# Products of the identity that nobody reads, placed in TensorE's longest waits in a decoder layer on eight cores

**Trace summary.** How to read it: one execution, slowest core, us unless ns; L and a number is a source line. 1 busy time by engine, 2 the same in 40 slices (tenths; PEclk the granted TensorE clock), 3 DMA queues, 4 the chain that set the end, 5 groups by cost and what they waited for, 6 DMA issues and landing times.

```text
span 550.2 us, 11750 instructions; the slowest of 8 cores (547.0 to 550.2 us)
## 1 busy us (share of the span) xinstructions
PE 502.4 (91%) x3224; PEld 245.2 (45%) x3224; DVE 356.1 (65%) x990; ACT 337.1 (61%) x578; POOL 158.8 (29%) x257
## 2 busy tenths in 40 slices
PE   1788798898999999999999999999999999998874
PEld 1344363443454444544454445444454445443331
DVE  2341743567656876688557855687668857776685
ACT  4152615677567767776677756786678755685522
POOL 3630610223313421234223431342123412332131
PEclk9999979799999999999999999999999999998999
DMA  7999994341654444445542574344434342222234
GB/s 184 155 244 214 220 228 100 97 128 43 172 103 114 134 135 135 116 135 136 134 134 61 123 175 104 97 136 134 135 117 135 96 95 78 79 77 77 78 120 187
DMA packets 43121, 71.09 MB, mean 129 GB/s; under 512 B 27953, under 2 KB 28081, under 8 KB 42162
## 3 DMA queue, kind: packets, MB, share of 16 engines
q1 hardware_dynamic: 41042, 59.34, 38.2%
q0 software_dynamic: 2016, 11.01, 11.0%
HBM read 56.18 MB, written 16.78 MB: 133 GB/s over the span
## 4 chain that ended last, share of the span: by engine, by line
PE 71%; DVE 8%; issue 7%; ACT 5%; DMA 4%; POOL 3%; SPq 1%; DVEq 0%; POOLq 0%; ACTq 0%
PE bk L325 34%; PE bk L493 16%; PE bk L332 8%; PE bk L341 3%; PE bk L419 2%; DMA sb_gpost<-gpost 2%; DVE sb_vhat L812 2%; DVE sb_xs L770 1%; ACT sb_junk L596 1%; POOL sb_rs L1039 1%; DMA sb_xa<-x 1%; DVE sb_tO L886 1%; PE bk L462 1%; PE bk L408 1%; PE bk L471 1%
## 5 line engine op out<-in xcount | busy, mean ns | idle before, releaser
L325 PE MATMUL bk<-sb_hT,sb_win_bf 128*128 128x512 bf16 x1088 | 260.4, 385 | 4.0 <-DVE sb_hT L780 3.2
L325 PEld LDWEIGHTS bk<-sb_hT,sb_win_bf 128*128 128x128 bf16 x1088 | 101.0, 99 | 113.3 <-issue 14.1
L493 PE MATMUL bk<-sb_wout_bf,sb_yT 128*128 128x512 bf16 x512 | 121.8, 381 | 7.4 <-DVE sb_tO L886 5.5
L1047 POOL TENSOR_TENSOR sb_yT<-sb_tA,sb_gu 128x512 bf16<-128x512 f32 x32 | 50.2, 1570 | 91.8 <-DVE sb_tA L831 80.5
L493 PEld LDWEIGHTS bk<-sb_wout_bf,sb_yT 128*128 128x128 bf16 x512 | 47.2, 98 | 66.2 <-issue 15.8
L886 DVE TENSOR_TENSOR sb_tO<-bk,sb_gpost 128x512 f32<-128x512 f32 x64 | 43.9, 686 | 45.2 <-ACT sb_junk L675 43.0
L675 ACT ACTIVATE sb_junk<-bk 128x512 bf16<-128x512 f32 x64 | 38.2, 597 | 52.8 <-PE bk L493 49.6
L332 PE MATMUL bk<-sb_win_bf,sb_hT 128*128 128x512 bf16 x256 | 60.1, 380 | 0.0
L892 DVE SCALAR_TENSOR_TENSOR sb_xd<-sb_tO,sb_r,sb_xd 128x1024 f32<-128x1024 f32 x32 | 41.1, 1284 | 13.9 <-POOL sb_r L1059 10.7
L841 DVE TENSOR_TENSOR sb_E<-sb_E,sb_EBT 128x512 bf16<-128x512 f32 (+1 forms) x64 | 44.8, 741 | 0.1
L831 DVE SCALAR_TENSOR_TENSOR sb_tA<-bk,sb_vgcol,sb_biasA 128x128 f32<-128x128 f32 x128 | 36.0, 343 | 7.4 <-PE bk L431 7.4
(11 more groups left out here) (85 smaller groups left out, 586.5 us busy)
## 6 DMA issues: line engine op xcount, KB each, us to landing
sb_xd<-x SPq DMA_DIRECT2D x32, 512.0 KB, 4.1
out<-sb_xd SPq DMA_DIRECT2D x32, 512.0 KB, 2.9
sb_xa<-x SPq DMA_DIRECT2D x28, 512.0 KB, 5.0
sb_win_bf<-win POOLq DMA_DIRECT2D x4, 1024.0 KB, 27.0
sb_xa<-x POOLq DMA_DIRECT2D x4, 512.0 KB, 16.2
sb_xa<-mem SPq DMA_DIRECT2D x4, 512.0 KB, 18.5
sb_wout_bf<-wout POOLq DMA_DIRECT2D x2, 1024.0 KB, 17.3
sb_wmem_bf<-wmem POOLq DMA_DIRECT2D x1, 1024.0 KB, 23.2
```

The lines of the kernel that those rows point to most:

```text
L325: r = q.matmul(out=o[:], lhsT=win_cols(k, col, P), rhs=hT[s % 2][:, k, :], start=(k == 0), stop=(k == 7))
L493: r = q.matmul(out=o[:], lhsT=yT[n % 3][:, k, :], rhs=wout_bf[half][:, k, :], start=(k == 0), stop=(k == 7))
L1047: q.tensor_tensor(out=yT[n % 3][:, 0:4, :], in0=tA[n % 2][:].rearrange("p (g c) -> p g c", g=4), in1=gu[s % 2][:, :, t * P:(t + 1) * P], o ...
```

**Old kernel.**

- time, median of 3 runs: 551.75 us (550.69 to 552.11)
- the profiled execution's own time: 551.76 us
- its span on the slowest core (core 3): 550.2 us
- spans of the 8 cores: 547.0 to 550.2 us
- mean granted TensorE clock: 0.983 on core 3, 0.989 on the other seven

**Computes.**

```python
h = rms_norm(x, pre_norm_g)
a_u, a_v, sq, sk, sv, mq, z = split(h @ w_in)            # 1024 -> 2816 columns
y_a = chunked_spatial_gating(gelu(a_u), gelu(a_v), ...)  # 4 groups, chunks of 128
y_b = sliding_window_attention(sq, sk, sv, sinks, rel_bias)   # window 128, 4 heads of 64
mk, mv = split(rms_norm(mem, mem_norm_g) @ w_mem_kv)     # 256 memory tokens a sequence
y_c = memory_cross_attention(mq, mk, mv)                 # 4 heads of 64
y = concat(y_a, y_b, y_c) * silu(z)
out = x + rms_norm(y @ w_out, post_norm_g)
```

**Patch.** A helper `stay_busy` multiplies the identity by itself four times over (one 128x512 product into a PSUM bank that holds nothing needed), a given number of times, with no signal. It is called at seven places: ahead of and after the four first transposes (21 products), at the memory's first two transposes (12), ahead of the first memory logits (4), ahead of the third pair of memory logits (10, behind a new wait for `v_bias`), around `y_transposes` in the two steps with a second tile of logits (4 and 6 each, behind a wait for ScalarE's read of the bank), and after the first output projection of step 28 (6): 73 products in all.

```diff
     def tensor(q):
+        def stay_busy(o, count):
+            for _ in range(count):
+                q.matmul(out=o[:].rearrange("p (a b) -> p a b", a=4), lhsT=ident_bf[:],
+                         rhs=ident_bf[:].unsqueeze(1).to_broadcast([P, 4, P]), start=True, stop=True)
...
         q.wait_ge(v_ident, 1)
+        stay_busy(bk[B_D], 8)
         for ja in range(4):
             transposes(ja)
+            stay_busy(bk[B_D], (5, 3, 1, 4)[ja])
...
         project(0, G_Z[5])
+        stay_busy(bk[B_D], 10)
         transposes(8)
+        stay_busy(bk[B_D], 2)
         transposes(9)
...
         project(0, G_Z[2])
+        stay_busy(bk[B_D], 4)
         mem_logits(0, 0)
...
             spatial(n)
             if k < 0:
+                q.wait_ge(v_bias, 1)
+                stay_busy(bk[B_D], 10)
                 mem_logits(0, 2)
...
+            if w1 is not None:
+                q.wait_ge(a_lg, lg_sw(w1, 0) + 1)
+                stay_busy(bk[B_LG + lg_sw(w1, 0) % 2], 4)
             y_transposes(n)
+            if w1 is not None:
+                stay_busy(bk[B_LG + lg_sw(w1, 0) % 2], 6)
...
             out_project(k, 0)
+            if k == LAST + 1:
+                stay_busy(bk[B_LG + lg_sw(NT - 1, 0) % 2], 6)
             if has_n:
                 mem_values(n)
```

**Effect.** New time over old: 0.9935, so faster.

| | before | after |
|---|---|---|
| time, median | 551.75 us | 548.46 us |
| spans of the 8 cores, profiled execution | 547.0 to 550.2 us | 542.0 to 545.8 us |
| the profiled execution's own time | 551.76 us | 547.41 us |

The ratio of after to before is 0.9935, with a 95% interval of 0.9916 to 0.9954: 3.6 us faster (2.5 to 4.6). The profile after is that of core 1, the slowest of its execution.

The account below looks back on a forecast made before the run. TensorE was taken to bound the middle and most of the start, waiting and then running at half clock; 1.5 + 2.5 + 2.5 + 0.7 - 0.7 = 6.5 us gained gave 545.2 us, range 541.5 to 549.0.

Parts of the forecast that it names:

- the memory's tiles: Projection behind the 3.38 us wait: 3.62 against 1.73 us, plus some 0.8 us in the next transposes and projection; gain 2.5 us.
- the memory logits: 32 short products at 3.60 instead of 1.95 us, logits and values beside them another 1.2; gain about 2.5 us.
- the last steps: 2.80 instead of 1.89 us, then some 0.5 in the next group: 1.4 us, half of it passing; gain 0.7 us.
- the first tiles: First slab's 40 products take 10.8 us against 8.79 in the second; most should pass unless loads end the wait; gain 1.5 us.
- The cost: Added products at 0.22 us each, nearly all 73 in idle time; loss of 0.7 us allowed for those that aren't.

**Why the prediction had the direction, and a gain nearly twice too large.**

The prediction was 545.2 us, a gain of 6.5 us; the gain was 3.6 us (2.5 to 4.6), inside the range but short of the likeliest case.

**The main cause of the gain.** TensorE no longer falls to half its clock behind the wait for the memory's tiles (`transposes(8)` and `(9)` in the diff), behind that for the memory logits, and in the last steps with slab work (26 and 27). On all eight cores the granted clock in these stretches went to 1.00. From the memory's second transpose to the first products of the memory's keys now takes 4.79 us on every core, where it took 6.13 to 7.71 (median 6.47): 1.7 us. From `spatial` of tile 0 to the window values of tile 0 takes 6.13 us, where it took 6.13 to 8.19 (median 7.28): 1.2 us. From the `y_transposes` of step 26 to the next `spatial` takes 5.68 us, where six of eight cores took 7.15 to 7.30: 1.6 us. Together this is about 4.4 us on a typical core; the memory's second transpose comes 0.4 us later than before, and at the start of the last output projection 3.5 us stand (medians 537.5 and 534.0; medians of stretches needn't add up). That the fill is what does it was shown by keeping the three places and their semaphores but cutting the products there from 32 to 6: the clock fell again on seven of eight cores behind each of the first two waits and on five in steps 26 or 27, and the ratio to before was 1.0011 (0.9991 to 1.0030). With those 32 products and no others the clock held in all three places, yet the ratio was only 0.9977 (0.9958 to 0.9995): the fall came one step later instead, in step 27 (4.53 us at the median for a stretch of 3.52), where the whole change has fillers too. On the slowest core that fall is 1.5 of the 2.2 us by which the end lies behind that of the whole change.

In the Trainium skill, "TensorE: Matmul & The Clock Gate", Part 1, the throttled state is the default, and activity releases it to the one other level, 2.4 GHz after 1.2. The trace agrees on the two levels: 0.50 and 1.00 of the granted clock, 3.62 and 1.89 us for the same eight products.

**The term that failed: the first tiles, put at 1.5 us.** The prediction had seen that 40 products of the first slab took 2 us longer than the same products later, and let the faster slab reach the end "unless the loads, which are saturated there, end the wait". They do. With only the first tiles' products the kernel took 551.43 us (ratio 0.9990, 0.9979 to 1.0001: 1.2 us at most), and the change without them kept the gain (548.72 us, ratio 0.9941). TensorE finished 40 products of the first slab some 2 us earlier and then waited up to 2.2 us for the next piece of weights and 1.1 to 1.6 us for tile 4. With half of the first three pieces of the weights not loaded and set to zero (HBM reads of 53.82 MB instead of 56.18), the same products started the fifth transpose 2.6 us earlier and made the kernel 1.4 us faster. The chain of waits of before, on core 3, showed TensorE here and not a load, because at its lower clock TensorE was only just later: the trace has tile 4 landing at 30.47 us, and ScalarE, which first had to read TensorE's products, squaring it from 30.67. On core 0 before, the chain named that load already (from 15.47 us, 16.30 us long). The chain names the last to arrive, not by how much.

**The terms that were mis-sized: the memory's tiles and the memory logits, at 2.5 us each.** They were read from core 3 of before, the slowest core and the one with the deepest falls: 7.71 us where the others took 6.1 to 6.5, and 8.19 us where they took 6.1 to 7.6. Core 3 had 2.9 and 2.1 us to gain, close to the terms; a typical core gained 1.7 and 1.2. (A slip is in the first term: it sets 3.62 us, which includes the end of the last product, against 1.73, which doesn't; like for like it is 1.89.) How much of this the time keeps goes by the slowest core of each execution, and that is another one after the change. In the profiled executions the last output projection starts 4.4 us earlier on core 1 after, the slowest, than on core 3 before: the three falls that core 3 had are worth 6.6 us and the long middle 0.4, but the memory's second transpose starts 2.6 us later on core 1 after (71.06 us) than on core 3 before (68.50). Of that, 1.7 us is a fall in the second slab, which core 3 before did not have. The prediction had no term for it.

**The term that was too small: the last steps, at 0.7 us.** They gave 1.6 us on six of eight cores, and all of it is kept: from the `spatial` that follows to the start of the last output projection takes 30.78 to 30.80 us on every core, before as after. The prediction had halved this term because VectorE takes over there; it doesn't take the gain.

**The cost, put at 0.7 us,** is not to be seen. Ten products took 2.32 us, inside waits whose rest was still 0.58 and 1.33 us on core 1. On cores of before where no fall came, the stretch to tile 0's window values took the same 6.13 us and that of step 26 the same 5.68 us without the products as with them.

**What is left of the falls.** In the second slab, behind waits for weights and tiles at 30 to 44 us that the change does not fill, the clock still falls on four of eight cores (three of eight before), for 1.7 to 2.8 us, and among them are the slowest three after (1, 7 and 3). With the products at the first tiles left out it falls on four of eight too, so they aren't what brings it. That these falls hold the slowest cores back is read from the traces; filling those waits wasn't tried.

**What to carry to other kernels.**

A wait on TensorE can cost twice: itself, and the half clock behind it. Fill it: here ten products of 0.23 us each held the clock through waits of about 3 us, and two did not; what lies between wasn't tried. Then look at the next wait, since a fall that is prevented in one place can come in the next. Check that what follows is bound by TensorE, for behind saturated loads a faster clock only makes the next wait longer. Size such a change from all cores: here the slowest core of the profiled execution was the one with the deepest falls, and its rows overstated what the kernel got back, since after the change another core was the slowest, for another reason.

**What the runs showed of the hardware that was not expected.**

- Two waits of 0.96 and 1.42 us, with 0.38 us of transposes between them, were enough for a fall: in step 26 before on six of eight cores, and in step 27 on six of eight once step 26 was filled, though before, with step 26 unfilled, step 27 with the same two waits had none on any core. They don't always bring one: with only the first tiles' products added, five of eight cores have a fall in neither step. What decides isn't shown.
- The falls are not the same on all cores of one execution. The same instructions took 6.13 to 7.71 us behind the memory's wait before, and 4.79 us on every core once the wait was filled: the fill takes the spread away too.
- In the long middle stretch all cores run dense products at a granted clock of 1.00 (core 3 before: 248.55 of 250 us busy). In the Trainium skill, "TensorE: Matmul & The Clock Gate", Part 1, a limiter holds a die at 13/16 of the clock once three of its cores run dense matmuls; the eight profiled executions show no level but 0.50 and 1.00.
